# A decoder layer on eight cores: block 2's final squares are added up on Pool during block 4's output projection instead of ahead of block 3's

## What was changed

The four Pool additions of block 2's final squares move from ahead of block 3's FFN pairs to ahead of block 4's, behind the four weight loads there. The `ones` matmul that sums them moves from block 4's output projection into the first group of the up-projection, behind the last `ones` of block 4's FFN norm, and ScalarE's root of it goes behind that norm's root. The PSUM bank and the row for the root are taken there too.

```diff
@@ walk (which bank and which root row)
                     for q in range(2):
+                        if t == 1 and pi == 0 and n == 0 and q == 0:
+                            self.hold_stat("fin", 2)
+                            self.take_root("fin", 2)
                         self.take_banks(len(S), "up", q, j, S)
                         if pi == 0 and n == 0 and q == 0:
                             self.rest_stat("ffn", TILES[t][-1])
+                            if t == 1:
+                                self.rest_stat("fin", 2)
@@ walk_proj
-        if kind == "po" and b == LASTB:
-            self.hold_stat("fin", 2)
...
-                if kind == "po" and b == LASTB:
-                    self.take_root("fin", 2)
-                    self.rest_stat("fin", 2)
@@ TensorE
-            def closing(t, b):
+            def closing(*norms):
                 def ready_sums():
-                    ones("ffn", b)
-                    if t == 1:
-                        ones("fin", 2)
+                    for kind, b in norms:
+                        ones(kind, b)
                 return ready_sums
...
-                    after = {3: closing(t, blks[bi - 1])} if bi else None
+                    after = {3: closing(("ffn", blks[bi - 1]))} if bi else None
...
             def up_stage(t, pi):
+                norms = ((("ffn", 2),), (("ffn", LASTB), ("fin", 2)))[t]
...
-                              mid=(lambda: ones("ffn", TILES[t][-1])) if first else None)
+                              mid=closing(*norms) if first else None)
@@ ScalarE, out_stage
-                    if b == LASTB:
-                        close("fin", 2)
@@ ScalarE, up_stage
                 if pi == 0:
                     close("ffn", TILES[t][-1])
+                    if t == 1:
+                        close("fin", 2)
@@ Pool, pairs_stage
                 for bi, b in enumerate(blks):
-                    if (kind, b) == ("ffn", 3):
-                        w.wait_ge(dve_done, DVE("bg", 3, (LASTB,)))
-                        fold("fin", 2, (0, 2), (1, 3), (4, 1), (0, 4))
                     if (kind, b) == ("ple", 2):
                         fold("mix", 4, (2, 3), (0, 2))
                     if bi == len(blks) - 1:
                         weights(4)
+                    if (kind, b) == ("ffn", LASTB):
+                        fold("fin", 2, (0, 2), (1, 3), (4, 1), (0, 4))
                     for oc in range(8):
```

## The program it belongs to

```python
def layer(r, p, ...):
    h = rmsnorm(r, g_mix)
    proj = h @ w_in                                   # u | B | C | h
    ...                                               # pooling mixer -> y_pool, gated short conv -> y_conv
    r = r + jnp.concatenate([y_pool, y_conv], axis=-1) @ w_out
    h2 = rmsnorm(r, g_ffn)
    up, ffn_new = causal_dwconv(h2 @ w_up, ffn_prev, ffn_conv_w, ffn_conv_b)
    a, v = jnp.split(up, 2, axis=-1)
    r = r + (jax.nn.silu(a) * v) @ w_down
    gate = jax.nn.sigmoid(rmsnorm(r, g_ple) @ w_ple_gate)
    r = r + gate * (p @ w_ple_proj)
    return r, ...
y = rmsnorm(r, g_final)                               # rmsnorm: x * rsqrt(mean(x*x) + EPS) * g
```

## Baseline

| what | value |
| --- | --- |
| time, median of 3 runs | 809.53 us (lowest 809.2) |
| the profiled execution's own time | 808.72 us |
| its span on the slowest core | 807.4 us (the cores: 806.5 to 807.4) |
| mean granted TensorE clock | 0.994 of full speed |
| TensorE matmul busy | 783.0 us, 97% |
| VectorE / ScalarE / Pool busy | 566.2 / 351.4 / 353.1 us |
| chain that ended last | TensorE 88%, VectorE 5%, DMA 2%, Pool 1% |

### One profiled run, no edit

The page is one execution under the profiler, slowest core; times in us unless marked ns, Lnnn a source line. Parts: engine busy times, 40 slices in busy tenths (PEclk is TensorE's granted clock), DMA queues, the critical chain, the costliest instruction groups (busy, mean ns, idle before and its releaser), DMA issues.

```text
span 807.4 us, 12690 instructions; the slowest of 8 cores (806.5 to 807.4 us)
## 1 busy us (share of the span) xinstructions
PE 783.0 (97%) x4098; PEld 765.3 (95%) x4098; DVE 566.2 (70%) x841; ACT 351.4 (44%) x583; POOL 353.1 (44%) x442
## 2 busy tenths in 40 slices
PE   5999999999999999999999999999999999999994
PEld 4999999999999999999999999998999999999993
DVE  4688856977746774677664787884897876677456
ACT  3722444555104451454547555124562251355563
POOL 3741044444312445244547674237255154346452
PEclk9999999999999999999999999999999999999997
DMA  8964497073563227243356229794388957656624
GB/s 252 279 185 119 117 290 204 23 201 105 157 190 105 79 79 206 85 127 105 109 155 179 74 69 279 212 270 117 112 238 226 318 151 205 186 163 209 187 78 170
DMA packets 37215, 133.48 MB, mean 165 GB/s; under 512 B 4352, under 2 KB 7040, under 8 KB 36384
## 3 DMA queue, kind: packets, MB, share of 16 engines
q0 software_dynamic: 30928, 107.38, 47.6%
q1 hardware_dynamic: 6224, 25.30, 10.0%
HBM read 119.44 MB, written 14.07 MB: 165 GB/s over the span
## 4 chain that ended last, share of the span: by engine, by line
PE 88%; DVE 5%; DMA 2%; issue 1%; POOL 1%; ACT 1%; DVEq 0%; POOLq 0%; ACTq 0%; SPq 0%
PE PS L629 72%; PE PS L615 13%; PE PS L658 2%; PE PS L810 2%; DMA R<-xT 1%; DVE H L1137 1%; DVE SCR L1256 1%; DMA WS<-wst 1%; DVE R L1137 0%; DVE GB L1270 0%; DVE SCR L1156 0%; DVE GB L1171 0%; DVE SCR L1165 0%; POOL GB L1464 0%; POOL H L1513 0%
## 5 line engine op out<-in xcount | busy, mean ns | idle before, releaser
L629 PE MATMUL PS<-H,WS 128*128 128x418 f32 (+3 forms) x2560 | 493.0, 351 | 0.4 <-DVE H L1137 0.2
L629 PEld LDWEIGHTS PS<-H,WS 128*128 128x128 f32 x2560 | 478.1, 188 | 7.0 <-issue 1.2
L1311 DVE SCALAR_TENSOR_TENSOR SCR<-PS,VEC,SCR 128x832 f32<-128x832 f32 (+3 forms) x288 | 247.1, 872 | 73.8 <-ACT SCR L1026 58.1
L1537 POOL TENSOR_TENSOR GB<-SCR 128x832 fp32r<-128x832 f32 (+3 forms) x72 | 112.3, 1560 | 200.3 <-DVE SCR L1311 123.6
L1026 ACT ACTIVATE SCR<-PS,VEC 128x832 f32<-128x832 f32 (+3 forms) x144 | 125.1, 875 | 114.8 <-PE PS L629 114.5
L1451 POOL DMA_DIRECT2D WS<-wst x196 | 107.7, 553 | 131.1 <-PE PS L629 96.1
L629 PE MATMUL PS<-GB,WS 128*128 128x416 f32 (+1 forms) x744 | 144.5, 352 | 0.4 <-DVE R L1283 0.3
L629 PEld LDWEIGHTS PS<-GB,WS 128*128 128x128 f32 x744 | 139.7, 189 | 2.6 <-issue 1.6
L615 PE MATMUL PS<-GB,WS 128*128 128x416 f32 (+1 forms) x552 | 108.0, 350 | 0.9 <-DVE GB L1198 0.8
L615 PEld LDWEIGHTS PS<-GB,WS 128*128 128x128 f32 x552 | 102.7, 188 | 2.5 <-issue 1.8
L1137 DVE SCALAR_TENSOR_TENSOR H<-R,VEC,PS 128x416 fp32r<-128x416 f32 (+1 forms) x104 | 61.3, 636 | 38.6 <-ACT PS L906 33.6
(11 more groups left out here) (90 smaller groups left out, 415.6 us busy)
## 6 DMA issues: line engine op xcount, KB each, us to landing
WS<-wst POOLq DMA_DIRECT2D x180, 512.0 KB, 6.0
yT<-R SPq DMA_DIRECT2D x4, 1664.0 KB, 9.6
WS<-wst POOLq DMA_DIRECT2D x16, 384.0 KB, 4.4
wm<-WS SPq DMA_DIRECT2D x8, 512.0 KB, 10.5
WS<-wm POOLq DMA_DIRECT2D x8, 512.0 KB, 12.3
R<-xT SPq DMA_DIRECT2D x2, 1664.0 KB, 11.8
R<-xT SPq DMA_DIRECT2D x6, 416.0 KB, 8.0
R<-xT SPq DMA_DIRECT2D x3, 832.0 KB, 11.5
```

What stands on the lines that cost most here:

```text
L629: ins = e.matmul(PS[:, homes.bank[name] + bi, 0:BN[c] + halo], lhs[:, k, :], rhs(c, k), start=k == 0, stop=k == nk - 1)
L1311: e.scalar_tensor_tensor(out=scr(A, S), in0=psv(bk, S, 2 - d, n + 2 - d), scalar=vcol(FW + 44 * (2 - d) + c), in1=scr(A, S), op0=ALU.mult, ...
L1537: e.tensor_tensor(out=g_wide(S, j - PARTS[pi][0]), in0=scr(A, S), in1=scr(V, S), op=ALU.mult).then_inc(pool_done, POOL.tick("g", j, S))
```

## On the chip

Change in run time: +0.46%.

The changed kernel took 813.42 us (median of 5 runs, 812.93 to 813.67) against 809.53 us before: ratio 1.0046, 95% interval 1.0034 to 1.0058, so it is slower by 3.9 us. The forecast was 811.4 us with a range up to 812.9.

What follows compares the result with a forecast made beforehand. The prediction took TensorE to bound the kernel where the change acts: 809.53 us plus 1.7 us net for the exchanged pauses and 0.2 us for the moved matmul, +1.9 us, gave 811.4 us, range 809.8 to 812.9.

Steps and rivals of the forecast that it cites:

- the moved column sum: Block 2's final-norm matmul, moved behind the second and third pairs, was forecast to add 0.2 us there.
- the old pause: TensorE's 1.66 us wait for Pool's last addition of block 3's squares in block 4's outputs; forecast to go.
- a new pause: Ahead of block 4's first column sum, TensorE waits some 3.8 us for Pool's loads, moved adds and first pair.
- the trade of the pauses: In block 4's outputs, a 1.66 us TensorE pause is exchanged for a longer one: +1.7 us net.
- the price of the pause: At block 4's first column sum, TensorE goes on near 562.0 instead of 560.19; nothing behind gives it back.
- The way to the other side: Pool gets block 4's loads out sooner, the pair's wait costs at most 1.66 us: about 809.3 us; no separate chance given.

## Looking back

### Why the direction was right and the size wrong

The change made the kernel 3.9 us slower for two reasons. Pool's four additions (4.55 us) stand between the weight loads and block 4's first pair, so that TensorE stands still for 3.45 us instead of 1.66 us; that and the moved column sum cost 1.7 us. And behind the longer standstill TensorE's granted clock is at half, 0.50 (1.2 of 2.4 GHz), for some microseconds, which costs about 2.2 us more. With the standstill filled with useless matmuls, and the wait unchanged, the granted clock stayed at 1.00 and the changed kernel took 810.61 us against 808.91 us before, 1.7 us over instead of 3.9 us.

- That the old pause would go was right: the last addition of block 3's squares is there in time, and the three column sums follow one another.
- That Pool's order would open a new pause was right in mechanism and size. The forecast had a wait of 3.8 us, measured 3.45 to 3.47 us on all cores. It had +1.7 us for the trade of the pauses (its own times, 562.0 less 560.19, give 1.8); counted from block 3's first column sum on the same core, block 4's first comes 11.58 us later instead of 10.06 us, which is 1.5 us.
- The moved column sum costs its 0.19 us, as forecast (+0.2 us), and nothing else was seen. With the column sum, its bank and its root moved and Pool's additions left where they were, the kernel took 809.14 us against 808.91 us.
- The step that failed is the price of the pause: the sum, +1.7 and +0.2 us, counted its length alone and took the matmuls behind it at full speed, with no term for a slower clock. On core 0 the granted clock was 0.50 to 0.51 from 561.30 to 567.50 us; on core 3 it averaged 0.75 and then 0.55 from 563.40 to 568.40 us. From block 4's first column sum to the second half of the up-projection's first group it took 5.73 to 5.75 us on six cores and 6.81 and 6.93 us on two, instead of 3.97 to 3.99 us. Less the 0.19 us of the moved sum that is 1.9 us more on the average of the cores; the run times give 2.2 us (3.9 - 1.7), where each of the two differences is known to about 1 us, so the two agree. That the slowest core pays for the long cases isn't shown: in both traces of the changed kernel the core with the longest span was one with the short case (5.73 us), which had reached this place later than the others.
- At this place the kernel before gave no row that showed this: its pauses of 1.62 to 1.67 us left the clock at 1.00, so a term by the length of the wait alone looked complete. Elsewhere its trace did show it. The rows below are from core 3, the first from the timeline of TensorE, the second from the busy time by stretches: at the start, among waits for other engines, a single column sum takes 0.68 us, as the first one behind the long pause does on core 0 after the change, where later ones take 0.35 us (the clock in the records reads 1.00 there, so only the duration shows it); and at the end, where TensorE has nothing left to do, its granted clock is 0.50. A pause of over twice the harmless length called for a term of its own, and the range of 809.8 to 812.9 us left too little room for it.

```profile
10.27 0.68 PE L658 MATMUL PS<-H,ONES 128*128 128x416 f32 x1 [1.18 <-ACT H L887]
800.00:807.00 7.00, 0.00 (x0) 0.00 (x0) 3.49 (x7) 0.00 (x0) 0.00 (x0) 0.50 0.63 243
```

- The way to the other side that the forecast named, loads that Pool gets out sooner, did not come about: Pool was idle for 5.42 us until TensorE's outputs allowed the loads. What helps is to put the additions into those 5.42 us, ahead of the loads: both pauses vanish and the kernel takes 807.21 us against 808.91 us.

The Trainium skill, "TensorE: Matmul & The Clock Gate", section "Part 1: The HAM clock gate", says that half speed is the resting state of the array's clock and that activity of TensorE lifts it, with 1.2 and 2.4 GHz as the two levels. The trace agrees for the changed kernel: 1.00 while TensorE is busy, 0.50 behind a pause of 3.45 us, 1.00 again after it had worked for some microseconds.

Open: why the slow stretch came later, and cost less, on some cores than on others; their pauses were equally long.

### What to carry to other kernels

Price a wait on TensorE by its length and, where it is clearly longer than the pauses that the kernel has already shown to be harmless, by slow matmuls behind it as well; read the granted clock of the microseconds behind the longest pauses before summing, and look for slow stretches behind idle time anywhere in the trace, its start and its end included. Work that is moved onto an in-order engine belongs where that engine is idle (here the 5.42 us ahead of the loads), not between the event that another engine releases and the result that it waits for. Useless matmuls in a wait are a clean way to tell the price of idleness from the price of the wait.

### What the hardware showed that was not expected

In the kernel before, two more additions on Pool lengthened the pause to 4.04 us, and the time went from 808.91 to 831.46 us. Behind the pause the granted clock was 0.50 (until 560 us on the slowest core), then about 1.00 for a few microseconds, and then 0.81 on all eight cores until about 725 us, some 160 us, before it came back to 1.00 under the same load. With 20 spare matmuls in that pause, and the additions kept, the three times that enter the ratio were 810.94, 811.04 and 813.07 us and the clock stayed at 1.00 in the profile. This points to the idleness as what set it off, but does not show it: the pause was left empty on one chip and filled on another. Nor is it settled why the 3.45 us pause of the changed kernel, which comes 40 matmuls later in the program, was followed by 0.50 but in no run by 0.81 (no core of its nine runs had a mean granted clock under 0.99).
